# A hybrid gating and neighbourhood-attention layer: eight weight loads of the output projection change places in the DMA queue of the attention stage

**Trace summary.** One profiled execution on the slowest core, in us unless ns is written; L12 is line 12 of the kernel. 1 busy time (PEld: TensorE's weight loads), 2 busy tenths in 40 slices (PEclk: granted clock), 3 DMA queues, 4 the chain that ended last, 5 costly groups with the idle time before them and its releaser, 6 DMA issues.

```text
span 369.5 us, 6430 instructions; the slowest of 8 cores (367.3 to 369.5 us)
## 1 busy us (share of the span) xinstructions
PE 356.9 (97%) x2420; PEld 294.0 (80%) x2420; DVE 204.5 (55%) x454; ACT 168.8 (46%) x359; POOL 100.3 (27%) x95
## 2 busy tenths in 40 slices
PE   7699999999999999999999999999998999999996
PEld 7576677888888888888888888878787888788884
DVE  1465566585656635588424397435477787322422
ACT  3243235653545424436442743436487997511200
POOL 2100000433210211043542180004657989200000
PEclk9899999999999999999999999999999999999999
DMA  7999965248799175980728707334267786703022
GB/s 197 298 322 293 272 190 196 68 164 159 142 212 214 54 125 169 312 238 16 271 62 219 265 0 208 119 115 126 80 184 217 206 251 201 220 10 114 30 112 88
DMA packets 40543, 62.26 MB, mean 169 GB/s; under 512 B 17584, under 2 KB 22192, under 8 KB 39488
## 3 DMA queue, kind: packets, MB, share of 16 engines
q1 hardware_dynamic: 40512, 61.85, 58.2%
HBM read 57.29 MB, written 6.85 MB: 174 GB/s over the span
## 4 chain that ended last, share of the span: by engine, by line
PE 74%; issue 11%; POOL 9%; DMA 3%; DVE 1%; SPq 1%; ACT 1%; POOLq 0%; DVEq 0%; ACTq 0%
PE banks L320 21%; PE banks L322 21%; PE banks L321 21%; POOL bias L574 7%; DMA mod_blocks<-w_mod 3%; PE banks L673 2%; PE banks L718 2%; PE banks L633 2%; PE banks L883 2%; PE banks L823 1%; PE banks L860 1%; POOL w_a L557 1%; PE banks L686 1%; PE banks L846 1%; SPq L361 1%
## 5 line engine op out<-in xcount | busy, mean ns | idle before, releaser
L320 PE MATMUL banks<-act_hi,w_a 128*128 128x512 f32 x160 | 63.5, 397 | 0.0
L321 PE MATMUL banks<-act_lo,w_a 128*128 128x512 f32 x160 | 62.4, 390 | 0.0
L322 PE MATMUL banks<-act_hi,w_a 128*128 128x512 f32 x160 | 62.3, 389 | 0.0
L972 ACT ACTIVATE w_a<-w_raw 128x512 fp32r<-128x512 f32 x64 | 38.6, 629 | 41.8 <-DMA w_raw<-weights 29.2
L1240 DVE TENSOR_TENSOR w_a<-w_raw,w_a 128x512 fp32r<-128x512 f32 x52 | 34.2, 686 | 39.4 <-ACT w_a L972 39.4
L320 PE MATMUL banks<-w_a,act_hi 128*128 128x512 f32 x96 | 38.5, 401 | 0.9 <-DVE act_lo L1343 0.9
L574 POOL TENSOR_TENSOR bias<-mask,bias 128x440 f32<-128x440 f32 x32 | 35.9, 1134 | 8.7 <-DMA bias<-bias_tables 8.6
L538 POOL TENSOR_TENSOR h_rstd<-h_meansq,minus_half 128x8 f32<-128x8 f32 x14 | 23.9, 1710 | 49.9 <-DVE h_meansq L1282 49.9
L322 PE MATMUL banks<-w_a,act_lo 128*128 128x512 f32 x96 | 37.5, 390 | 0.0
L321 PE MATMUL banks<-w_a,act_hi 128*128 128x512 f32 x96 | 37.4, 390 | 0.0
L320 PEld LDWEIGHTS banks<-act_hi,w_a 128*128 128x128 f32 x160 | 30.0, 188 | 6.7 <-issue 0.2
(11 more groups left out here) (136 smaller groups left out, 667.2 us busy)
## 6 DMA issues: line engine op xcount, KB each, us to landing
w_raw<-weights SPq DMA_DIRECT2D x72, 256.0 KB, 4.5
mod_blocks<-w_mod SPq DMA_DIRECT2D x8, 1024.0 KB, 10.3
bias<-bias_tables SPq DMA_DIRECT2D x32, 220.0 KB, 4.2
w_gate<-w_gate SPq DMA_DIRECT2D x8, 512.0 KB, 6.3
x_t<-x_rows SPq DMA_DIRECT2D x6, 512.0 KB, 6.6
x_cols<-x_columns SPq DMA_DIRECT2D x6, 512.0 KB, 5.2
v_win<-v_rows SPq DMA_DIRECT2D x12, 240.0 KB, 4.6
v_rows<-v_sb SPq DMA_DIRECT2D x30, 80.0 KB
```

Source lines behind the costliest of these rows:

```text
L320: nc.tensor.matmul(bank, left[0], right[0], start=first, stop=False)
L321: nc.tensor.matmul(bank, left[0], right[1], start=False, stop=False)
L322: return nc.tensor.matmul(bank, left[1], right[0], start=False, stop=last)
L972: nc.scalar.activation(w_slot(n)[:, 0, :], raw[n % RAW][:], ACT.Copy).then_inc(w_hi, 1)
```

**Old kernel.**

| what | value |
|---|---|
| time, median of 2 runs | 372.22 us (371.86 to 372.58) |
| profiled execution: its time, and its span in the trace (slowest core) | 371.25 us, 369.5 us |
| spans of the 8 cores | 367.3 to 369.5 us |
| granted TensorE clock, mean of each core | 0.990 to 1.000 |
| PE busy | 356.9 us (97%) |
| DVE, ACT, POOL busy | 204.5 (55%), 168.8 (46%), 100.3 us (27%) |
| chain that ended last: PE, issue, POOL, DMA | 74%, 11%, 9%, 3% |

**Task.**

```python
h = rms_norm(x, norm_g) * (1 + scale) + shift          # x (1, 4096, 1024)
a_u, a_v, a_g, b_q, b_k, b_v, b_g = split(h @ w_in)    # seven parts of 512 columns
# A: chunked spatial gating
out_a = gelu(a_u) * (w_s @ rms_norm(gelu(a_v)) + b_s) * silu(a_g)
# B: neighbourhood attention, 8 heads of 64, window 8x16 on a 64-wide grid
s_lat = q @ k_window * scale + bias        # learned relative bias, masked outside the window
s_ctx = q @ k_ctx * scale                  # 256 context keys
p = softmax([s_lat, s_ctx])
out_b = (p @ [v_window, v_ctx]) * silu(b_g)
y = x + gate * (concat(out_a, out_b) @ w_out)          # w_out (1024, 1024)
```

**Patch.** The first four late blocks (4 to 7 of the output projection) are issued behind bias 4, 5, 6 and 7 instead of behind bias 6, 9, 11 and 13. The first four blocks of the second half (8 to 11) are issued behind the last bias load, that of item 31, instead of behind bias 22, 25, 28 and 30. What each engine computes, and in what order, stays.

```diff
-LATE_LOADS, LAST_LOADS = (6, 9, 11, 13), (22, 25, 28, 30)
...
-    late_loads = ({t: NIN + HALF + k for k, t in enumerate(LATE_LOADS)}
-                  | {t: NIN + KT + k for k, t in enumerate(LAST_LOADS)})
+    late_loads = {BRING + k: NIN + HALF + k for k in range(HALF)}
...
                 if h == MASK_AT and 1 < g + 1 < NG:
                     load_mask(g + 1)
 
+            for n in range(NIN + KT, NIN + KT + RAW):
+                load_w(n)
             sp.wait_ge(scored, ITEMS // 2)
```

**Effect.** Change in run time: -0.64%.

The changed kernel takes 369.85 us (median of 11 runs, 369.44 to 370.94) against 372.23 us of the kernel before (10 runs): ratio 0.9936, 95% interval 0.9919 to 0.9954, so about 2.4 us less. A twelfth run of 371.02 us is on record outside these; with it the median is 369.92 us. The profiled execution took 370.36 us, its span is 368.6 us on the slowest core, which is now core 0; the rows of before are of core 1.

A forecast was written before the change was run, and what follows sets the result against it. The attention stage was taken as bound by a nearly full TensorE and the bias ring in turns. Half of 3.38 us of waits, less 0.3 us, was taken as 1.3 us: 372.2 - 1.3 = 370.9 us, range 369.3 to 372.5.

The forecast's parts named there:

- The ceiling: Attention stage: TensorE idles 0.84 + 1.32 + 0.43 = 2.59 us, about all that reordering loads can return.
- The clearest case: Bias issued at 273.08, behind a weight block at 271.42; GpSimd idles 2.30 us; expected a microsecond or two sooner.
- The longest wait, 3.58 us: GpSimd's wait for a bias in the attention stage; stays, as the bias is late because its buffer came free late.
- The late wait of 1.08 us: GpSimd's wait for a bias at 304.85 us in the attention stage; should mostly go.
- The early weights delay the biases of items 5 to 7: Bias 5 to 7 now stand behind weight blocks in the load queue; 0.3 us taken off the gain.
- Removing an issue and removing its 256 KB: Among the bias loads, eight issues of about 0.57 us go, and 256 KB each from the busiest DMA stretches.
- Half of 3.38 us of waits reaches the end: GpSimd's waits of 2.30 + 1.08 us: perhaps half reaches the end, as ring and TensorE alternate as limit; less 0.3 us.
- The other side: Early weights delay bias 5 to 7 on the chain, later relief meets full TensorE: about 372.8 us; no separate chance given.

The follow-up runs named there:

- The first form of that run: Changed kernel plus eight 2 KB issues in the weight blocks' old places, unread buffer not allocated last: 371.66 us against 371.94 us, ratio 0.9979.

**Why the forecast had the right direction and too small a size.**

The main cause of the 2.4 us (369.85 against 372.23 us, ratio 0.9936, 0.9919 to 0.9954) is the traffic of the moved weight blocks. Eight blocks of 256 KB no longer move among the bias loads of the attention stage, so these land sooner (those of items 11 to 15 in 3.9 instead of 5.1 us), GpSimd waits less for them (6.7 instead of 8.4 us), and TensorE gets its next item sooner (it waits 1.9 instead of 2.9 us for VectorE; all are means of the eight cores). With the eight loads left in their old places and only cut from 256 to 2 KB (so that part of the output projection was not computed), the kernel before took 369.58 us against 371.10 us (ratio 0.9956, 0.9937 to 0.9974) and needed 64.16 us from the first item to the last, where the changed kernel needs 64.39 us and the kernel before 65.81 us (means of eight cores).

Point by point:

- *The ceiling is TensorE's idle time, 2.59 us in three stretches.* Held. The attention stage became 1.42 us shorter, and TensorE is now busy 22.00 of 22 us in the middle stretch, where it idled 1.32 us; over the three stretches it idles 1.86 us on the traced core.
- *The clearest case is the bias issued less than two microseconds behind a weight block; it should come a microsecond or two sooner.* Held on the traced cores: its wait of 2.30 us is gone. As a mean of the eight cores item 12 starts 0.43 us sooner and item 15 0.85 us sooner. On the traced cores its load was issued no sooner, at 273.30 against 273.08 us; it landed sooner.
- *The longest wait, 3.58 us, stays, because its buffer came free late.* Held: 3.21 us on the traced core of the changed kernel, and 3.0 instead of 3.1 us as a mean of the eight.
- *The late wait of 1.08 us should mostly go.* Half held on the traced core: that wait, ahead of item 26, is gone, but two items later a wait of 1.21 us stands in its place, behind the loads of the last group's values. As a mean of the eight cores the waits from item 22 on fell from 1.8 to 1.2 us. The last items, 22 to 31, still became 0.44 us shorter as a mean, 16.57 to 16.13 us.
- *The early weights delay the biases of items 5 to 7 by 0.3 us in all.* This term was wrong. Those biases do land later, 3.9 instead of 2.9 us behind their issue by the medians between 250 and 258 us, but items 4 to 11 start at the same times to 0.1 us: nothing waits for them there.
- *Removing an issue and removing its 256 KB were put in one breath.* They are not alike. With eight issues of 2 KB added to the changed kernel in the old places, each as long as before (0.58 us), it took 369.18 us against 371.10 us (0.9953, 0.9936 to 0.9969) and kept its short attention stage, 64.05 us. The first form of that run took 371.66 us against 371.94 us; there the attention stage was as short, 64.18 us, and the time was lost ahead of it, for a cause that stays open.
- *Half of 3.38 us of waits reaches the end, less 0.3 us: 1.3 us.* The step that was sized wrong. For a mean core it comes near: the stage became 1.42 us shorter, and with the changed kernel run again the mean of the cores' spans fell by 1.52 us. That is in part luck, as the half was a guess, the waits were those of one core, and the 0.3 us taken off were not lost. But the time is that of the slowest core, which fell by 2.26 us in that series, because the distance from the mean to the slowest shrank from 1.71 to 0.97 us. This term of 0.74 us was not in the sum. Its size is uncertain: on another chip, with the loads cut to 2 KB or added as 2 KB, the distance shrank by 0.27 and 0.35 us only. Why the cores draw together stays open; in the attention stage itself they range over 1.6 us before and over 1.2 and 1.6 us in the two traces of the changed kernel.
- *The other side, early weights ahead of the chain and late relief that meets a full TensorE.* It did not come, for the reason in the fifth point. With only the early blocks moved something like its second half is seen: 371.77 us against 371.94 us (0.9990, 0.9964 to 1.0015), and a lead of 0.57 us at item 22 that is 0.19 us at item 31. The late blocks still stood among the bias loads there, but with them moved too 0.30 us of the early blocks' lead was lost again. With only the late blocks moved the ratio was 0.9969 (0.9949 to 0.9989).

The Trainium skill, "DMA: Bandwidth & Descriptors", section "Issuing engines are not separate DMA queues", calls the sequencer's time to initiate a DMA "usually small relative to the DMA itself". The trace agrees: an issue of a weight block takes 0.57 us, and the block lands 4.5 us behind it (median). That the bytes cost the time, and not the issues, is shown by the runs alone.

Not settled: whether the transfers meet in the core's own DMA engines or in the memory that the cores share. That was not tried. Nor were the values of the next group, 240 KB each, moved, which still stand among the bias loads.

**What to carry to other kernels.**

Where a ring of small buffers feeds the engine that is nearly full, keep large transfers that nobody needs yet out of the stretch in which the ring turns: put them where the DMA engines idle, ahead of it or behind its last load, if their own buffers are free by then. Count the bytes that share the stretch, not the places in the queue. And when the time is that of the slowest of several cores, look at all of them: here the slowest gained more than the mean, and more than the rows of one core had shown.

**What the runs showed of the hardware.**

- A load of 2 KB, 16 bytes for each of 128 partitions, issued right behind a bias load of the same queue, took 3.4 to 3.8 us to land in this stage (medians of the traced cores), about as long as the 220 KB of a bias (3.4 to 3.6 us in the same runs) and not much less than a weight block's 256 KB (4.5 us in the kernel before). Still the 2 KB loads cost the others nothing that was seen.
- The same eight added loads went with a gain of 0.47% or of 0.21% (0.9953 and 0.9979), with the unread buffer behind all others or among them, on two chips. The attention stage was the same, so the rest lies ahead of it. The intervals overlap (to 0.9969, from 0.9951); the cause is open.
